# One transfer for the pieces of both experts of a pair in a mixture-of-experts block

**Profile.** The page is one execution under the profiler, slowest core; times in us unless marked ns, Lnnn a source line. Parts: engine busy times, 40 slices in busy tenths (PEclk is TensorE's granted clock), DMA queues, the critical chain, the costliest instruction groups (busy, mean ns, idle before and its releaser), DMA issues.

```text
span 1703.4 us, 16425 instructions
## 1 busy us (share of the span) xinstructions
PE 1540.5 (90%) x6496; PEld 818.6 (48%) x6496; DVE 456.5 (27%) x673; ACT 294.4 (17%) x467; POOL 89.6 (5%) x92
## 2 busy tenths in 40 slices
PE   6999999999989986888899999889989889989985
PEld 5787555566568866523235333335333336323332
DVE  4842131242266555201022011102101103101113
ACT  5542120132154343100001000001000001000001
POOL 2000122122010021000000000000000000000000
PEclk8999999999989997899999999999999999999998
DMA  7554323342403157299999899998999998999993
GB/s 271 194 187 160 124 99 124 99 149 99 148 1 100 51 158 293 82 422 421 422 421 402 363 422 422 421 421 337 422 421 421 421 422 339 422 422 421 422 421 140
DMA packets 98218, 489.88 MB, mean 288 GB/s; under 512 B 8384, under 2 KB 12688, under 8 KB 47968
## 3 DMA queue, kind: packets, MB, share of 16 engines
q1 hardware_dynamic: 96912, 484.68, 71.2%
q0 software_dynamic: 944, 4.07, 0.8%
q10 hardware_dynamic: 288, 0.07, 0.0%
HBM read 486.70 MB, written 2.10 MB: 287 GB/s over the span
## 4 chain that ended last, share of the span: by engine, by line
PE 71%; DMA 20%; DVE 5%; ACT 2%; issue 1%; SPq 1%; POOL 0%; DVEq 0%; ACTq 0%
DMA ring<-in_moe_w_up 19%; PE bank L1105 14%; PE bank L1147 12%; PE bank L747 12%; PE bank L1133 7%; PE bank L711 4%; PE bank L712 4%; PE bank L713 4%; PE bank L1089 4%; PE bank L887 2%; PE bank L857 1%; PE bank L1004 1%; PE bank L977 1%; PE bank L759 1%; DVE w_lo L305 1%
## 5 line engine op out<-in xcount | busy, mean ns | idle before, releaser
L1105 PE MATMUL bank<-ring,xg 128*64 128x512 f32 x2048 | 503.0, 604 | 68.3 <-DMA ring<-in_moe_w_up 66.4
L1105 PEld LDWEIGHTS bank<-ring,xg 128*64 128x64 f32 x2048 | 167.0, 138 | 401.1 <-issue 263.0
L1147 PE MATMUL bank<-ring,scr 128*64 128x512 f32 x1024 | 223.3, 593 | 9.8 <-ACT scr L1419 9.8
L747 PE MATMUL bank<-ring,xt 128*128 128x512 f32 (+1 forms) x512 | 209.5, 567 | 2.1 <-ACT proj L1217 2.1
L1863 DVE TENSOR_TENSOR scr<-bank,scr 128x512 f32<-128x512 f32 x16 | 11.1, 692 | 540.6 <-PE bank L1105 540.6
L1147 PEld LDWEIGHTS bank<-ring,scr 128*64 128x64 f32 x1024 | 79.4, 137 | 143.4 <-issue 137.8
L747 PEld LDWEIGHTS bank<-ring,xt 128*128 128x128 f32 x512 | 94.6, 202 | 98.9 <-issue 95.8
L1133 PE MATMUL bank<-scr 128*128 128x512 f32 x256 | 114.0, 598 | 4.4 <-issue 2.9
L1409 ACT ACTIVATE scr<-bank 128x512 f32<-128x512 f32 x16 | 9.6, 597 | 536.4 <-PE bank L1105 536.4
L1877 DVE TENSOR_TENSOR proj<-proj,bank 128x512 f32<-128x512 f32 x128 | 88.1, 688 | 31.0 <-PE bank L1133 30.3
L1868 DVE COPY scr<-bank 128x512 f32<-128x512 f32 x32 | 20.6, 686 | 234.4 <-PE bank L1147 234.4
(11 more groups left out here) (261 smaller groups left out, 1387.9 us busy)
## 6 DMA issues: line engine op xcount, KB each, us to landing
ring<-in_moe_w_gate SPq DMA_DIRECT2D x128, 1024.0 KB, 17.2
ring<-in_moe_w_up SPq DMA_DIRECT2D x128, 1024.0 KB, 20.4
ring<-in_moe_w_down SPq DMA_DIRECT2D x128, 1024.0 KB, 19.4
ring<-in_w_in SPq DMA_DIRECT2D x52, 1024.0 KB, 4.8
ring<-in_w_out SPq DMA_DIRECT2D x16, 1024.0 KB, 5.8
scr<-in_x SPq DMA_DIRECT2D x2, 1024.0 KB, 6.3
ring<-in_cmp_w_k SPq DMA_DIRECT2D x2, 1024.0 KB, 5.2
ring<-in_cmp_w_v SPq DMA_DIRECT2D x2, 1024.0 KB, 5.8
```

Of the source, the lines that this page charges most:

```text
L747: last = pe.matmul(proj_bank(q, tau)[:, 0:width], XT[:, c, tau * P:(tau + 1) * P], rhs, start=c == 0, stop=c == KC - 1)
L1105: last = pe.matmul(bank[w][64 * u:64 * u + 64, :], xg[:, c, (2 * i + u) * SLOTS:(2 * i + u + 1) * SLOTS], expert_slot(k)[:, cc * NCH:(cc + ...
L1147: last = pe.matmul(bank[2 + n][64 * u:64 * u + 64, :], hT[:, c, 64 * u:64 * u + 64], expert_slot(k)[:, n * NCH:(n + 1) * NCH], start=c == ...
```

**Starting point.**

- Median of three runs: 1701.85 us (1701.61 to 1703.11)
- The profiled execution's own time: 1705.5 us
- Its span: 1703.4 us
- TensorE matmul busy: 1540.5 us (90%)
- Hardware DMA queue q1: 484.68 MB, 71.2% of sixteen engines' span
- VectorE, ScalarE, GpSimd busy: 27%, 17%, 5%
- Chain that ended last: TensorE 71%, DMA 20%, VectorE 5%

**Reference program.**

```python
def expert_block(args):
    tok, w, e = args
    xb = xt[tok]
    hid = jax.nn.silu(xb @ w_gate[e]) * (xb @ w_up[e])
    return (hid @ w_down[e]) * w[:, None].astype(xb.dtype)
```

**Change tried.** SyncE steps through the 24 pieces by twos. Each step waits until both slots are free (the count is higher by one) and issues one transfer that fills two neighbouring slots with the same piece of both experts. The semaphore of the even slot stands for both, and TensorE's wait for an odd piece goes to that of the even one before it. Sizes, order of the matmuls and places in the ring stay.

```diff
@@ -499,6 +499,7 @@
 
         def expert_piece(eng, k, pair):
 
+            k -= k % 2
             before = MOE_PIECE // FRONT_SLOTS if k % EP < FRONT_SLOTS else 0
             eng.wait_ge(slot_loaded[k % EP], 32 * pair + 16 * (before + k // EP + 1))
 
@@ -579,17 +580,18 @@
 
             def pair_loads(e, pair):
 
-                for k in range(PAIR_PIECES):
+                for k in range(0, PAIR_PIECES, 2):
                     if isinstance(pair, int) and pair == 0 and k < EP:
                         if k < FRONT_SLOTS:
-                            sp.wait_ge(piece_used, MOE_PIECE - FRONT_SLOTS + k + 1)
+                            sp.wait_ge(piece_used, MOE_PIECE - FRONT_SLOTS + k + 2)
                         elif k == FRONT_SLOTS:
                             sp.wait_ge(out_saved, 2 * OUT_CH)
                     else:
-                        sp.wait_ge(piece_used, pair * PAIR_PIECES + (MOE_PIECE - EP + k + 1))
+                        sp.wait_ge(piece_used, pair * PAIR_PIECES + (MOE_PIECE - EP + k + 2))
                     w, j = ((gate_v, up_v)[k // 2 % 2], k // 4) if k < 16 else (down_v, (k - 16) // 2)
-                    sp.dma_start(expert_slot(k),
-                                 w[bass.ds(e + k % 2, 1), :, j * PIECE:(j + 1) * PIECE].rearrange("e p n -> (e p) n")
+                    at = (k % EP) * PIECE
+                    sp.dma_start(ring[:, at:at + 2 * PIECE].rearrange("p (u n) -> p u n", u=2),
+                                 w[bass.ds(e, 2), :, j * PIECE:(j + 1) * PIECE].rearrange("u p n -> p u n")
                                  ).then_inc(slot_loaded[k % EP], 16)
 
             pair_loads(0, 0)
```

**Effect.** The edit hardly moved the run time (+0.32%).

The changed kernel takes 1706.13 us (median of 14 runs, 1700.10 to 1713.65). Timed beside it the kernel before takes 1700.65 us. The ratio is 1.0032, with a 95% interval of 1.0018 to 1.0045: slower by about 5.5 us, where 4.2 us less was forecast. The profiled execution took 1709.67 us, its span is 1707.6 us.

A forecast was written before the change was run, and what follows sets the result against it. It took the DMA engines to bound the expert weights: 1701.85 - 5.1 (closing packets saved) + 0.9 (ring freed by twos) = 1697.7 us, with a range of 1690 to 1703 us.

The forecast's parts named there:

- the DMA bounds the experts' part: Expert weights: DMA engines are the bound, nearly every slice from 1180 to 1380 us at 418 to 424 GB/s, queue 97.0% filled.
- a place where savings are lost: Under each gather, the twelve pieces refilling the ring buy nothing, since the gather's 15.52 us of matmuls hold it; takes off 12%.
- halving the transfers saves their closing packets: Expert weight stream: 384 transfers become 192, each engine loses 192 small closing packets; 169 x 30 ns = 5.1 us saved.
- Waiting for both pieces costs about as little, and off the path: TensorE's wait for both pieces of a pair: costs about as little as freeing by twos (0.9 us), and off the path.
- freeing the slots by twos costs 0.9 us: Ring slots: the second comes free one matmul later, 0.22 us, mattering where the DMA had stopped, at most four times: 0.9 us.
- The time between two uses: TensorE's alternate use of a pair's pieces: the second comes free one matmul later, put at 13.95/64 = 0.22 us.
- The way to a slower time that it named: Merged transfer alternating between arrays 4 MB apart read at 1% less: about 1711 us; slower by over 0.2% had chance 0.08.

**Why the prediction was wrong.**

It forecast 1697.7 us, and the kernel took 1706.1 us. The main cause of the outcome is TensorE's clock. A pair's gate and up matmuls come in four groups, one for every four pieces of 1 MB, and at the full clock TensorE is done with a group before the next pieces have landed. When it has to wait for the pieces of both experts at once, it idles 2.9 us for each group in one stretch, in place of 1.8 us in stretches of 0.4 and 1.4 us. The clock then falls more often to the level of 1.2 GHz (mean granted clock 0.956 against 0.968), and where the group that runs at it is the last one ahead of a gather of the next experts' tokens, or of the end, 1.65 to 3.0 us are lost: 8.1 of the 9.8 us that the experts' part of the profiled execution grew by. The wait alone, with everything else as before, took 1704.3 us against 1701.0 (ratio 1.0027); the changed kernel with 1.5 us of matmuls that nobody reads in each of three groups ahead of every gather and of the end took 1699.1 us against 1699.5 (ratio 1.0001). The profiled executions agree. From the first gate matmul to the end they take 995 us in the kernel before and 997 us with those extra matmuls, in the changed kernel and in the kernel before alike, with none of the four last groups long. With ring slots freed by twos alone they take 998 us with one long, with that and TensorE's wait for both but two separate transfers 1000 us with two, with TensorE's wait alone 1003 us with four, and in the changed kernel 1005 us with four. (With 2.7 us of extra matmuls in every pair the changed kernel took 1001 us with none long; there the extra matmuls themselves stood on the chain of waits, as at 1211.67 us.)

- **That the DMA bounds the experts' part** was right for the stretches between gathers. The stream runs at about 421 GB/s in both kernels. It was not the whole bound: at the gather after every fourth pair (two experts each) the ring of twelve slots fills and the DMA stands still until TensorE is through the gather, the scatter and the first down matmuls, so TensorE's time from the last landing to the freed slot is on the path. The prediction saw this only as a place where savings are lost, not as one where TensorE's own speed counts.
- **That halving the transfers saves their closing packets, an estimate of 30 ns each and 5.1 us in all,** failed. The small packets fell from 1232 to 607 in the stretch from 1180 to 1380 us, and the rate stayed at 421 GB/s. I had taken the spread of slices between 418 and 424 GB/s for a price; it is the grain of the slices, and the changed kernel's slices spread from 415 to 429. The Trainium skill (DMA: Bandwidth & Descriptors, section "The descriptor swizzle") has 1 MiB over 128 partitions, issued by GpSimd, as eight data pairs and one completion for each engine. The counts in the traces agree for these transfers that SyncE issues: over the whole span there are 8384 packets under 512 B before and 5312 after, 3072 fewer, which is 16 for each of the 192 transfers saved. The Trainium skill (the same page, section "Measured") gives 341 GB/s for a transfer of 1 MB that GpSimd issues and 425 for one of 16 MB; here, with several transfers outstanding, 1 MB and 2 MB run alike at about 421.
- **"Waiting for both pieces costs about as little, and off the path"** is the step that turned the sign. In matmuls it is true: from the last landing to the end of a group at the full clock it is 6.2 us in both kernels. But the first matmul on the earlier piece, 1.07 us, also filled and broke up the idle time, and without it the clock fell in 18 of the 64 groups in place of 5; and ahead of a gather the wait is not off the path. The profile before gave the warning: the group of 32 records at 886.83 us took 8.78 us, the next one of 30 records 7.08 us, and the granted clock from 885 to 890 us was 0.73.
- **That freeing the slots by twos costs 0.9 us** was small as forecast. Alone it gave 1.0004, with an interval of 0.9989 to 1.0020, which does not tell 0.9 us from none. The time between two uses was taken too short: 13.95/64 = 0.22 us is the time for one record, and a matmul has two, so it is about 0.44 us on average, and 1.7 us for four times. The 9.8 us of the profiled executions leave 1.7 us beside the four long groups, but no run ties the two together.
- **The way to a slower time that it named,** a stream slower by 1% because a transfer alternates between two arrays 4 MB apart, did not occur: the stream stayed at about 421 GB/s. A slower time was given a chance of only 0.08, for the wrong mechanism.

The Trainium skill (TensorE: Matmul & The Clock Gate, sections "Part 1: The HAM clock gate" and "HAM oscillation") says that the gate passes half of the pulses or all of them by how busy the engine has been of late, and that waits for DMA between groups of matmuls can make it go back and forth. The traces agree: 0.50 and 1.00 take turns here, with groups of 28 records at 7.9 and at 6.2 us. By that rule the prediction should have asked what a coarser wait does to TensorE's idle time; it had no such step.

What stays open: whether the merge costs up to a tenth of a per cent of its own beside the wait. The whole change without the merge came to 1.0018 [1.0006, 1.0030], the changed kernel to 1.0032 [1.0018, 1.0045], and the intervals overlap. It is open too which counts for the clock, that the idle time grew from 1.8 to 2.9 us for each group or that it is no longer cut: both came together, and the 1.5 us of extra matmuls undid both. Why the lower clock falls so often on the last group of a pair is open in part. One part can be read off the timeline: a pair starts after the down matmuls with little idle time, and a long group leaves only about 1.2 us of idle time behind it, and the group after it was never long. The long groups of the changed kernel therefore fall on the second (7 of 16) and the fourth (8 of 16), and hardly on the first (1) and third (2). Why a group after 2.9 us of idle time is long at one time and not at another (7 of 23 were not) is not shown.

**What to carry to other kernels.**

Where TensorE waits for a steady DMA stream, merging transfers or waits can also lengthen and merge its idle stretches; look at the granted clock of the group that follows, and ask whether that group is one whose end releases something. Transfers of 1 MB with several outstanding already ran at the stream's full rate, so fewer of them bought nothing. A stage that is bound by the DMA on average can still have TensorE on its path, at the points where the ring is full.

**What the runs showed of the hardware that was not expected.**

- 192 transfers fewer, with 16 small closing packets each, changed the rate of a full queue by nothing that can be seen: 421 GB/s both ways.
- Idle stretches of 2.9 us between groups of 7.1 us brought the granted clock down again and again, after 16 of 23 such stretches (a mean of 0.97 from 710 to 1650 us, where the kernel before has 0.99), and in the pairs whose stretches a filler of 1.5 us cut to 1.6 us it stayed up. Before, most groups had idle stretches of 0.4 and 1.4 us with a matmul of 1.07 us between them, and the clock fell in 5 of 64 groups.
- A group that ran at the lower clock was never followed by another one: it takes up the idle time ahead of the next, about 1.2 us in place of 2.9.
- Extra matmuls whose result nobody reads made the changed kernel faster: a ratio of 1.0001 to the kernel before, where without them it had 1.0032.
- A float32 matmul of 64 columns by 512 with no partner took about as long as two on the two halves of the output partitions: 2.74/3 = 0.91 us for each of three fillers, and 13.95/16 = 0.87 us for each of the 16 couples of down matmuls.
